# Expert stage: a limit of six on the gathers that GpSimd has in flight

## The chip, the cores and the metric

One Trainium2 chip, one of its cores. The metric is the device time of one execution in microseconds (us). The kernel before was timed in three runs: median 4110.63 us, lowest 4108.34 us, highest 4116.09 us.

## What is computed

The program runs a two-layer transformer on 256 context tokens and 256 latent tokens of width 1024, and then a second block of other mixers on the latent tokens. Each of the two layers ends in an expert step (PEER). Per token and head it picks 16 of 16384 experts by product keys, gathers one row of 1024 numbers of `u` and one of `v` for each, and sums:

```python
s = jnp.einsum('thpk,hpnk->thpn', q, keys)
s_top, i_top = lax.top_k(s, PEER_TOPK)
cand = s_top[:, :, 0, :, None] + s_top[:, :, 1, None, :]
cid = i_top[:, :, 0, :, None] * N_KEYS + i_top[:, :, 1, None, :]
best, pos = lax.top_k(cand.reshape(tc, PEER_HEADS, -1), PEER_TOPK)
eid = jnp.take_along_axis(cid.reshape(tc, PEER_HEADS, -1), pos, -1)
g = jax.nn.softmax(best.astype(jnp.float32), -1).astype(hb.dtype)
act = jax.nn.gelu(jnp.einsum('td,thed->the', hb, u[eid]), approximate=False)
return jnp.einsum('the,thed->td', g * act, v[eid])
```

There are 8 heads. The first layer does this for 512 tokens, four tiles of 128; the second for the 256 latent tokens, two tiles.

## The kernel before

`build` (line 2362) runs the stages one after the other. The change lies in `stage_peer` (line 1127), which `peer` (line 2195) calls once for each layer, after the stage that makes the queries `q_t`.

A **step** is one head of one tile of 128 tokens: 32 steps in the first layer, 16 in the second (`steps`, line 1161). A step needs 16 gathers of `u` rows and 16 of `v` rows. One gather fetches for each of the 128 partitions the row of its own expert: 128 rows of 4 KB, 512 KB together. All gathers are indirect DMAs that GpSimd issues, 1024 in the first layer and 512 in the second.

The engines share the work of a step in this way:

- VectorE picks the experts of step b + 2 (`pick`, lines 1274 to 1335; the last of it raises `chosen`), and takes the dot product of each `u` row with the token (line 1370, raises `dotted`), one as each gather lands (line 1368). After the second dot of step b it makes the weights of step b - 1 (`weigh`, line 1347, called on line 1372).
- ScalarE does the exponentials, the GELU of a step's 16 dots (line 1258) and sixteen diagonal matrices of the weights (line 1248, raises `diag_ready` after each fourth).
- TensorE multiplies each diagonal matrix with the `v` rows of its gather into the sum of the tile (line 1223). It waits for the landing of the gather (line 1219) and, each fourth time, for the diagonals (line 1221). After each second gather it raises `added`.
- GpSimd (lines 1172 to 1187) issues the gathers in one fixed order: in round b, for k from 0 to 15, first the `u` gather k of step b (line 1182), then the `v` gather k of step b - 1 (line 1187). Round 0 has `u` alone and the last round `v` alone.

The rows of `u` land in a ring of 8 slots in the weights' buffer, those of `v` in a ring of 8 slots of their own (`RING`, line 1131). So GpSimd waits for the dot product of the `u` gather eight before (`dotted`, line 1181) and for the sum with the `v` gather eight before (`added`, line 1186), and at the start of a round for the picks (`chosen`, line 1176). It doesn't wait for any landing. Each slot has a semaphore of its own (`landed`) that a gather raises by 16; `landing(step, k)` (line 1163) is the value at which the gather of that step and k has landed.

No other stage runs beside the expert stage, and the loads of weights start again after it, since `u` uses their buffer.

Of the kernel before, what the change touches and what calls it, by code (L numbers as in the profile page):

```python
# [52 lines left out]
@contextmanager  # L53
def stage(nc, name):

    with ExitStack() as ctx:
        st = Stage(nc, name, ctx)
        yield st
        for s in st.sems:
            nc.gpsimd.sem_clear(s)  # L60
        nc.all_engine_barrier()  # L61
# [1060 lines left out]
HEADS, TOPK, KEYS = 8, 16, 128  # L1122
# [4 lines left out]
def stage_peer(nc, name, h, n_tiles, q_t, k_t, u, v, iota, ident, layer, y, diag, slots, landed, landed0):  # L1127

    RING = TOPK // 2
    with stage(nc, name) as st:
        v_ring = st.sb("ring", [P, RING, D])
        u_ring = slots.rearrange("p s k n -> p (s k n)").rearrange("p (s d) -> p s d", d=D)
# [26 lines left out]
        steps = n_tiles * HEADS  # L1161

        def landing(step, k):

            return landed0 + 16 * (2 * step + k // RING + 1)

# [3 lines left out]
        with nc.Block() as block:  # L1170
            @block.gpsimd
            def _(pool):
                for b in range(steps + 1):
                    if b < steps:

                        pool.wait_ge(chosen, b + 1)
                    for k in range(TOPK):
                        if b < steps:
                            if b * TOPK + k >= RING:

                                pool.wait_ge(dotted, b * TOPK + k - RING + 1)
                            pool.indirect_dma_start(u_ring[:, k % RING, :], None, u, bass.IndirectOffsetOnAxis(ap=picks[:, b % 4, k:k + 1], axis=0)).then_inc(landed[k % RING], 16)  # L1182
                        if b:
                            if (b - 1) * TOPK + k >= RING:

                                pool.wait_ge(added, ((b - 1) * TOPK + k - RING) // 2 + 1)
                            pool.indirect_dma_start(v_ring[:, k % RING, :], None, v, bass.IndirectOffsetOnAxis(ap=picks[:, (b - 1) % 4, k:k + 1], axis=0)).then_inc(landed[RING + k % RING], 16)  # L1187

            @block.tensor
# [1005 lines left out]
def peer(nc, weights, name, layer, n_tiles, consts, a, keys_t, h, h_t, y, landed, landed0):  # L2195

    with ExitStack() as ctx:
        sb = buffers(nc, ctx)
        q_t = sb(f"{name}_q_t", [P, n_tiles, HALVES, P])
        stage_linear(nc, f"{name}_q", weights, h_t, token_tiles(n_tiles), q_t, feature=True)  # L2200
        stage_peer(nc, f"{name}_experts", h, n_tiles, q_t[:, :, :, :], keys_t[:, :, :], a["peer_u"].rearrange("l e d -> (l e) d"),
                   a["peer_v"].rearrange("l e d -> (l e) d"), consts["iota"][:, :], consts["ident"][:, :], layer, y,
                   h_t[:, :, :].rearrange("p c (i t) -> p (c i) t", t=P), weights.slots[:, :, :, :], landed, landed0)
# [245 lines left out]
```

## Time and profile before

| | |
|---|---|
| median of three runs | 4110.63 us |
| the profiled execution, its own time | 4116.32 us |
| its span, first to last instruction | 4114.5 us |
| gathers of the first layer | from 785.7 us on |
| gathers of the second layer | from 2611.5 us on |
| busy: TensorE / VectorE / ScalarE / GpSimd | 3216.7 / 1883.1 / 693.8 / 1444.5 us |
| software DMA queue (the gathers) | 805.40 MB, 48.4% of 16 engines' span |

The profile gives busy time for each engine, groups of instructions by line, what ended an engine's idle time, and for DMAs the time from the start of the issuing instruction to the landing. A gather shows on GpSimd (POOL) as one DMA_INDIRECT; the transfer goes on after it. Semaphore waits are not shown as busy time; a wait is seen as idle time ahead of the instruction, with what ended it. "issue" as what ended it means that the profile shows nothing that the engine waited for.

### The profile page before, as it was taken

To read this page: it belongs to the slowest core of one execution; us is meant where nothing else is said; L and a number is where in the kernel's file an instruction comes from. 1 tells how busy PE (TensorE), PEld (TensorE's weight loads), DVE (VectorE), ACT (ScalarE), POOL (GpSimd) and SP (SyncE) were. 2 spreads that over 40 slices of the span, in tenths; PEclk is the share of its full clock that TensorE was granted. 3 is DMA by queue.
4 is the path that set the end of the run, shared out by engine and by line. 5 is a ranking of instruction groups with operands and counts; after the bars stand their busy time and mean duration, and the time that the engine had idled before them with its cause. 6 is when DMAs were issued, how large, how long until landed. Compare 5 with 4: busy or idle time off the path is not lost. (4 is left out here: it accounts for less than half of the span.)

```text
span 4114.5 us, 27553 instructions
## 1 busy us (share of the span) xinstructions
PE 3216.7 (78%) x8452; PEld 1515.4 (37%) x8452; DVE 1883.1 (46%) x4661; ACT 693.8 (17%) x1660; POOL 1444.5 (35%) x1540
## 2 busy tenths in 40 slices
PE   6978976587878787787859696578787777888888
PEld 2343433233333333332324244333333253644563
DVE  1015523466666666666540263666666323313100
ACT  0011310022121212121110311121212112022100
POOL 0000000277777777777710000477777500000000
PEclk8989887799999999999979797799999989998999
DMA  5114121399999999999952142699999843423233
GB/s 178 63 55 160 62 93 43 137 419 420 419 419 418 413 416 415 411 420 405 419 195 70 55 164 102 241 420 419 419 420 416 337 125 108 139 97 123 104 140 113
DMA packets 355215, 1028.10 MB, mean 250 GB/s; under 512 B 53492, under 2 KB 58100, under 8 KB 355060
## 3 DMA queue, kind: packets, MB, share of 16 engines
q0 software_dynamic: 221184, 805.40, 48.4%
q1 hardware_dynamic: 131824, 217.57, 15.4%
q10 hardware_dynamic: 2068, 3.47, 0.3%
q8 instruction: 63, 1.03, 0.1%
q14 instruction: 76, 0.62, 0.0%
HBM read 1025.19 MB, written 1.15 MB: 249 GB/s over the span
## 5 line engine op out<-in xcount | busy, mean ns | idle before, releaser
L1223 PE MATMUL l_peer_experts_acc<-l_peer_experts_ring,h_t 128*128 128x512 f32 x3072 | 1521.3, 640 | 422.0 <-ACT h_t L1248 256.2
L1182 POOL DMA_INDIRECT weight_slots<-in_peer_u,l_peer_experts_picks x768 | 722.2, 940 | 1552.8 <-DVE l_peer_experts_picks L1335 1310.1
L1370 DVE SCALAR_TENSOR_TENSOR weight_slots<-weight_slots,l_peer_experts_h 128x1024 f32<-128x1024 f32 x768 | 937.4, 1221 | 619.5 <-DMA weight_slots<-in_peer_u,l_peer_experts_picks 619.4
L1223 PEld LDWEIGHTS l_peer_experts_acc<-l_peer_experts_ring,h_t 128*128 128x128 f32 x3072 | 585.2, 202 | 1328.5 <-issue 874.0
L1187 POOL DMA_INDIRECT l_peer_experts_ring<-in_peer_v,l_peer_experts_picks x768 | 722.1, 940 | 268.1 <-issue 201.3
L1248 ACT ACTIVATE h_t<-const_ident,l_peer_experts_wgt 128x128 f32<-128x128 f32 x768 | 229.5, 387 | 198.9 <-DVE l_peer_experts_wgt L1351 198.9
L190 PE MATMUL l_peer_q_acc<-h_t,weight_slots 128*128 128x512 f32 (+1 forms) x512 | 171.3, 499 | 5.3 <-DVEq L282 5.3
L190 PEld LDWEIGHTS l_peer_q_acc<-h_t,weight_slots 128*128 128x128 f32 x512 | 100.3, 196 | 75.9 <-issue 62.4
L1234 ACT ACTIVATE l_peer_experts_soft<-l_peer_experts_best,l_peer_experts_low 128x16 f32<-128x16 f32 x48 | 14.8, 307 | 659.3 <-DVE l_peer_experts_low L1314 659.3
L190 PE MATMUL b_mlp_acc<-weight_slots,b_up 128*128 128x512 f32 x256 | 113.1, 605 | 12.1 <-DVEq L282 12.1
L1258 ACT ACTIVATE l_peer_experts_gel<-l_peer_experts_dots 128x16 f32<-128x16 f32 x48 | 10.4, 216 | 642.4 <-DVE weight_slots L1370 642.3
L190 PE MATMUL b_mlp_acc<-b_h_t,weight_slots 128*128 128x256 f32 x512 | 112.5, 383 | 2.2 <-ACTq L268 2.2
L190 PEld LDWEIGHTS b_mlp_acc<-b_h_t,weight_slots 128*128 128x128 f32 x512 | 98.4, 192 | 16.1 <-ACTq L268 2.5
L190 PE MATMUL b_g_acc<-weight_slots,b_h_t 128*128 128x512 f32 x192 | 88.4, 615 | 12.1 <-ACTq L268 12.1
L209 DVE COPY l_peer_q_t<-l_peer_q_acc 128x512 f32 (+1 forms) x16 | 8.2, 553 | 174.9 <-PE l_peer_q_acc L190 174.9
L616 PE MATMUL l_ln_turned<-const_ident,h_tiles 128*128 128x128 f32 x80 | 19.7, 428 | 73.8 <-DVE h_tiles L595 73.8
L190 PEld LDWEIGHTS b_mlp_acc<-weight_slots,b_up 128*128 128x128 f32 x256 | 49.6, 194 | 75.1 <-issue 75.1
L1370 DVE DVE_READ_ACCUMULATOR weight_slots<-weight_slots,l_peer_experts_h 128x1 f32 x768 | 63.5, 83 | 0.0
L2331 DVE TENSOR_TENSOR b_up<-b_up 128x8192 f32<-128x8192 f32 x1 | 8.7, 8693 | 119.0 <-PEq L61 119.0
L190 PE MATMUL ab_qk_acc<-h_t,weight_slots 128*128 128x512 f32 x128 | 58.2, 619 | 5.3 <-DVEq L282 5.3
L1195 PE MATMUL l_peer_experts_scores<-l_keys_t,l_peer_q_t 128*128 128x128 f32 x192 | 32.2, 296 | 37.7 <-DVE l_peer_experts_picks L1335 33.3
L190 PE MATMUL b_xbc_acc<-b_h_t,weight_slots 128*128 128x256 f32 x256 | 58.4, 389 | 1.9 <-ACTq L268 1.9
(424 smaller groups left out, 3296.4 us busy)
## 6 DMA issues: line engine op xcount, KB each, us to landing
weight_slots<-in_w_mod SPq DMA_DIRECT2D x24, 2048.0 KB, 8.0
weight_slots<-in_w_in SPq DMA_DIRECT2D x20, 2048.0 KB, 7.9
weight_slots<-in_peer_wq SPq DMA_DIRECT2D x8, 2048.0 KB, 8.1
weight_slots<-in_w_mlp_up SPq DMA_DIRECT2D x8, 2048.0 KB, 7.8
weight_slots<-in_w_mlp_down SPq DMA_DIRECT2D x8, 2048.0 KB, 7.7
weight_slots<-in_peer_u,l_peer_experts_picks POOLq DMA_INDIRECT x768, 9.9
l_peer_experts_ring<-in_peer_v,l_peer_experts_picks POOLq DMA_INDIRECT x768, 9.9
weight_slots<-in_gla_w_in SPq DMA_DIRECT2D x6, 2048.0 KB, 7.8
```

The costliest lines, as they stand in the source:

```text
L190: last = nc.tensor.matmul(acc[0:rows, half, bank, col:col + cols], lhs, rhs, start=(b == 0 and k == 0), stop=(b == kb - 1 and k == KC - 1))
L209: ins = nc.vector.tensor_copy(dst, src)
L616: last = nc.tensor.transpose(ps[:, i % 4, k, :], src, ident)
L1182: pool.indirect_dma_start(u_ring[:, k % RING, :], None, u, bass.IndirectOffsetOnAxis(ap=picks[:, b % 4, k:k + 1], axis=0)).then_inc(landed ...
L1187: pool.indirect_dma_start(v_ring[:, k % RING, :], None, v, bass.IndirectOffsetOnAxis(ap=picks[:, (b - 1) % 4, k:k + 1], axis=0)).then_inc( ...
L1195: last = nc.tensor.matmul(sc[:, step % 2, i, :], q_t[:, t, 2 * head + i, :], k_t[:, 2 * head + i, :], start=True, stop=True)
L1223: last = nc.tensor.matmul(acc[:, c * BANK:(c + 1) * BANK], diag[:, step % 2 * TOPK + k, :], v_ring[:, k % RING, c * BANK:(c + 1) * BANK], ...
L1234: nc.scalar.activation(soft[:, p, :], best[:, :], ACT.Exp, bias=low[:, p:p + 1], accum_out=tot[:, p:p + 1]).then_inc(soft_out, 1)
L1248: scaled = nc.scalar.activation(diag[:, step % 2 * TOPK + k, :], ident, ACT.Copy, scale=wgt[:, step % 2, k:k + 1])
L1258: nc.scalar.activation(gel[:, b % 2, :], dots[:, b % 2, :], ACT.Gelu).then_inc(gelu_done, 1)
L1370: nc.vector.scalar_tensor_tensor(row, row, 1.0, hp[:, :], ALU.mult, ALU.mult, accum_out=dots[:, b % 2, k:k + 1]).then_inc(dotted, 1)
L2331: stage_ops(nc, "b_sq", lambda link: link(nc.vector.tensor_tensor(up[:, :, :], up[:, :, :], up[:, :, :], ALU.mult)))
```

## The change

A gather is issued only when the gather three before it of its own kind, `u` or `v`, has landed. In a round in which one kind alone is issued (the first and the last) it is the sixth before it. The gathers and their order stay as they are, and so do all other waits.

```diff
     RING = TOPK // 2
+    FLIGHT = 6
...
             @block.gpsimd
             def _(pool):
+                def landed_u(step, k):
+
+                    if k < 0:
+                        step, k = step - 1, k + TOPK
+                    if step >= 0:
+                        pool.wait_ge(landed[k % RING], landing(step, k))
+
+                def landed_v(step, k):
+                    if k < 0:
+                        step, k = step - 1, k + TOPK
+                    if step >= 0:
+                        pool.wait_ge(landed[RING + k % RING], landing(step, k))
+
                 for b in range(steps + 1):
+
+                    back = FLIGHT // 2 if 0 < b < steps else FLIGHT
                     if b < steps:
 
                         pool.wait_ge(chosen, b + 1)
...
                                 pool.wait_ge(dotted, b * TOPK + k - RING + 1)
+                            landed_u(b, k - back)
                             pool.indirect_dma_start(u_ring[:, k % RING, :], None, u, bass.IndirectOffsetOnAxis(ap=picks[:, b % 4, k:k + 1], axis=0)).then_inc(landed[k % RING], 16)
...
                                 pool.wait_ge(added, ((b - 1) * TOPK + k - RING) // 2 + 1)
+                            landed_v(b - 1, k - back)
                             pool.indirect_dma_start(v_ring[:, k % RING, :], None, v, bass.IndirectOffsetOnAxis(ap=picks[:, (b - 1) % 4, k:k + 1], axis=0)).then_inc(landed[RING + k % RING], 16)
```

## Rows read from the trace of the kernel before

**Rows 1.** The page: DMA busy tenths and GB/s in 40 equal slices.

```profile
DMA  5114121399999999999952142699999843423233
GB/s 178 63 55 160 62 93 43 137 419 420 419 419 418 413 416 415 411 420 405 419 195 70 55 164 102 241 420 419 419 420 416 337 125 108 139 97 123 104 140 113
```

**Rows 2.** Stretches: busy us (x instructions) by engine, PE clock, DMA share, GB/s.

```profile
1000.00:1400.00 400.00, 316.67 (x667) 124.66 (x666) 269.72 (x701) 81.67 (x212) 298.42 (x318) 0.94 1.02 418
1400.00:1800.00 400.00, 317.20 (x672) 125.61 (x671) 270.24 (x703) 83.73 (x214) 297.93 (x318) 0.94 1.02 415
...
2800.00:3200.00 400.00, 319.01 (x667) 125.64 (x668) 264.27 (x674) 78.72 (x208) 298.87 (x319) 0.94 1.03 419
```

**Rows 3.** Timeline of POOL: start us, us, line, [idle before <-releaser].

```profile
787.08 0.94 POOL L1182 DMA_INDIRECT weight_slots<-in_peer_u,l_peer_experts_picks  x1 [0.30 <-issue]
788.32 0.94 POOL L1182 DMA_INDIRECT weight_slots<-in_peer_u,l_peer_experts_picks  x1 [0.30 <-issue]
...
850.18 0.94 POOL L1182 DMA_INDIRECT weight_slots<-in_peer_u,l_peer_experts_picks  x1 [0.30 <-issue]
851.42 0.94 POOL L1187 DMA_INDIRECT l_peer_experts_ring<-in_peer_v,l_peer_experts_picks  x1 [0.30 <-issue]
```

**Rows 4.** The u gathers that start in 812-826, 850-900, 1050-1100 and 1200-1600 us.

```profile
L1182 POOL DMA_INDIRECT weight_slots<-in_peer_u,l_peer_experts_picks x6: 937/941/942, 812.8 to 825.3; - x6
...
DMA to landing us min/median/max: 6.1/6.2/7.7
...
L1182 POOL DMA_INDIRECT weight_slots<-in_peer_u,l_peer_experts_picks x21: 937/941/942, 850.2 to 899.9; - x21
...
DMA to landing us min/median/max: 7.7/7.8/7.9
...
L1182 POOL DMA_INDIRECT weight_slots<-in_peer_u,l_peer_experts_picks x21: 937/941/942, 1049.3 to 1099.2; - x21
...
DMA to landing us min/median/max: 9.8/9.9/10.9
...
L1182 POOL DMA_INDIRECT weight_slots<-in_peer_u,l_peer_experts_picks x159: 937/941/955, 1200.4 to 1599.5; - x159
...
DMA to landing us min/median/max: 9.3/10.4/11.5
```

**Rows 5.** POOL's waits over the whole span: us in total, times, longest us.

```profile
POOL weight_slots L1182 <- issue: 214.7, 705, 0.3
POOL l_peer_experts_ring L1187 <- issue: 201.3, 651, 3.2
POOL l_peer_experts_ring L1187 <- PE l_peer_experts_acc L1223: 66.2, 115, 2.8
POOL weight_slots L1182 <- DVE weight_slots L1370: 27.9, 61, 1.5
```

**Rows 6.** Waits for gathers of VectorE and of TensorE's weight load, whole span.

```profile
DVE weight_slots L1370 <- DMA weight_slots<-in_peer_u,l_peer_experts_picks: 619.4, 725, 2.2
PEld l_peer_experts_acc L1223 <- DMA l_peer_experts_ring<-in_peer_v,l_peer_experts_picks: 452.4, 376, 2.3
```

**Rows 7.** Timeline of DVE and POOL around the ninth gather: a dot, and the gather behind it.

```profile
794.66 1.22 DVE L1370 SCALAR_TENSOR_TENSOR weight_slots<-weight_slots,l_peer_experts_h 128x1024 f32<-128x1024 f32 x1
...
796.16 0.94 POOL L1182 DMA_INDIRECT weight_slots<-in_peer_u,l_peer_experts_picks  x1 [0.68 <-DVE weight_slots L1370]
```

**Rows 8.** Timeline of the end of the first layer's expert stage, all engines.

```profile
2067.15 1.22 DVE L1370 SCALAR_TENSOR_TENSOR weight_slots<-weight_slots,l_peer_experts_h 128x1024 f32<-128x1024 f32 x1 [1.27 <-DMA weight_slots<-in_peer_u,l_peer_experts_picks]
...
2068.39 29.60 PE L1223 MATMUL l_peer_experts_acc<-l_peer_experts_ring,h_t 128*128 128x512 f32 x68 [0.52 <-DMA l_peer_experts_ring<-in_peer_v,l_peer_experts_picks]
...
2098.03 1.02 ACT L1262 ACTIVATE y_tiles<-l_peer_experts_acc 128x1024 f32<-128x1024 f32 x1 [24.38 <-PE l_peer_experts_acc L1223]
```

**Rows 9.** The u gathers of 785-812 us (first layer) and of 2645-2700 us (second).

```profile
DMA to landing us min/median/max: 4.4/5.7/6.6
...
DMA to landing us min/median/max: 6.6/7.1/7.2
```

## The prediction

> **What bounds the kernel now.** I read the page first, for the stretches in which the change can act at all. The DMA slices show two plateaus at 9 tenths and 411 to 420 GB/s, slices 9 to 20 and 27 to 31 [rows 1]: the expert stages of the two layers. Outside them no gather is issued, so the change does nothing there.
>
> Then the table of stretches inside the plateaus [rows 2]. In 400 us TensorE is busy 317 us, VectorE 270, GpSimd 298; the DMA share is 1.02, so all 16 DMA engines are busy without a break. GpSimd issues 318 gathers in 400 us, 400 / 318 = 1.258 us for one; in the second layer 400 / 319 = 1.254 us.
>
> The timeline of GpSimd shows what it could do by itself: 0.94 us for a gather and 0.30 us to the next, about 1.24 us [rows 3]. From 850.2 to 1049.3 us it did just that, for 160 gathers (80 of each kind): 199.1 / 160 = 1.244 us [rows 4]. So GpSimd is ahead of the pace of 1.258 by only 0.014 us for each gather, and two limits lie side by side. The time to landing says which is the tighter one. It rises from 6.2 us at 812 us to 7.8 at 850, 9.9 at 1050 and 10.4 from 1200 on [rows 4]. A landing time that grows under a constant rate of issue is a backlog that grows: 9.9 - 7.8 = 2.1 us over 160 gathers is 0.013 us for each, so the DMA engines take 1.244 + 0.013 = 1.257 us for a gather. Two readings, one from the growth and one from the count, agree on 1.258. **The DMA engines are the bound**, by their work on 512 KB, and GpSimd is held back now and then where its rings are full: 66.2 us before 115 v gathers, waiting for TensorE's sums, and 27.9 us before 61 u gathers [rows 5]. The consumers are fed as things land: VectorE waits 619.4 us for u, the weight load 452.4 us for v [rows 6].
>
> **What the change does, and what each part costs.** No gather, byte or consumer changes. It adds one wait to nearly every gather and moves the start of gathers to a later time.
>
> *Does the limit bind?* With 10.4 us to landing and one gather each 1.258 us, 10.4 / 1.258 = 8.3 gathers are in flight now. Under the limit gather j + 6 starts when gather j has landed, so the landing time becomes 6 x 1.258 us less GpSimd's wake-up. For the wake-up the nearest row is one behind a dot: the dot ends at 794.66 + 1.22 = 795.88 us, the gather that waited for its slot starts at 796.16 us, 0.28 us later [rows 7]. A wake-up by a landing isn't in this trace; I take 0.28 us. So the landing time should settle at 7.55 - 0.28 = 7.3 us. Before, it passes that ahead of 850 us [rows 4]; from there on GpSimd stands at the new wait for almost every gather. In the second layer it is at 7.1 us around 2645 to 2700 us [rows 9], so the limit begins to bind a little later in that stage.
>
> *The number of waits.* In the first layer u has 10 in round 0 and 16 in each of 31 rounds, v has 13 in round 1 and 16 in each of 31: 506 + 509 = 1015. In the second, 250 + 253 = 503. Together 1518.
>
> *What a wait costs GpSimd when it is already met.* The first gathers of the stage wait for nothing but the one before and follow after 0.30 us; the first u gather of round 2, at 850.18 us, has two waits (picks and slot), the v gather behind it has a slot wait, and each follows after the same 0.30 us [rows 3]. So a second, met wait is 0, to within the 0.01 us of the rows. The far bound, a second gap of 0.30 us for each wait, would be 1.258 to 1.54 us and some 430 us in all; the row of a gather with two waits excludes it. I take 0. A met wait that cost 0.01 us would bring GpSimd to 1.254 us, still within the pace.
>
> *What it costs when it isn't met.* GpSimd stands still, and behind it on its queue is nothing but the later gathers; nothing else is issued there. What matters is whether the DMA engines run dry meanwhile. A gather that finds the queue empty lands 4.4 us after its start, the lowest of the first layer [rows 9]. With the wake-up, gather j + 6 could land 0.28 + 4.4 = 4.7 us after gather j has landed; it is due only 7.55 us after it. 2.9 us of queued work remain, more than two gathers. So the engines stay full, at 0 loss; the cover is gone only if the time to landing without a queue is above 7.3 us.
>
> *What goes away.* The waits for `added`, 66.2 us [rows 5], turn into waits for landings: u lands 3.1 us sooner after its issue, so weights, diagonals and sums come sooner after the issue too, and a ring slot is free before GpSimd wants it. As the engines behind were never dry (10.4 us against 4.4), that saves 0.
>
> *The end of the stage.* After the last u landing, the dot starts at 2067.15 us, 68 matmuls run from 2068.39 us for 29.60 us, and the sum is copied at 2098.03 us [rows 8]. The last u gather is the 1007th in the queue of the first layer in either kernel, and the DMA engines reach it at the same time. The tail of v gathers is held by ring slots as it is now. 0 again. The start, with u alone, has 4 to 6 in flight by the rows' landing times of 4.4 to 6.6 us, and the limit of that round is six: 0.
>
> The sum is 0 us, on the profiled execution's 4116.3 us, which is 5.7 us (0.14%) over the median of the runs, 4110.6 us. I carry the sum to the median: **4111 us**. About 0.2%, 8 us, is what a measurement of this kernel can tell from no change.
>
> **The rivals.**
>
> *Faster: fewer in flight make the DMA engines quicker.* The rows allow it as far as GpSimd's own pace, 1.244 us: (1.258 - 1.244) x 1518 = 21 us, 4090 us. For it speaks that all gathers of 850 to 1050 us ran at 1.244 us with 8 to 10 us to landing, whereas the later stretch with 10.4 us shows 1.258 us [rows 2, 4]. Against it speaks that this first stretch was filling the queue, and that its DMA pace with the growth taken into account is 1.257 us: the same at 8 us as at 10.4. The Trainium skill, "DMA: Bandwidth & Descriptors", section "Latency and other measured facts", has a rule that would make this rival true: HBM latency is 0.2 us on average and 2 us at high load, and a lighter load makes the fixed cost smaller. Here the rate stays at 415 to 418 GB/s, so the load is not lighter; the rule would shorten a landing, and the pace by rows is not set by that. Chance 0.08.
>
> *Slower: the time to landing is no queue but the transfer's own.* If at full rate a gather needed more than 7.3 us by itself, six in flight could not carry the pace, and every gather would wait for one that is still under way. With the 7.8 us of 850 to 900 us as the transfer's own time, one gather would take (7.8 + 0.28) / 6 = 1.347 us, 0.089 us more than now, x 1518 = 135 us: 4246 us. It decides from 7.3 us on. Against it: 6.2 us at 812 to 826 us with GpSimd at its full pace, and 7.1 us in the second layer for 50 us on end [rows 4, 9]. The same skill page, section "Anatomy of one DMA", speaks for it in kind: most of a fixed cost of about 2 us is the completion's receipt, and a wait for completion puts that into the chain of issues. By its formula a 512 KB gather takes an estimated 3.2 us; this case's row is 4.4, and both are below 7.3. Chance 0.07.
>
> *Slower: the new waits make GpSimd the bound.* Its margin is 0.014 us for each gather. If each wait cost 0.03 us, a tenth of its gap, the pace would be 1.274 us: 0.016 x 1518 = 24 us, 4135 us. The two-wait row speaks against it. Chance 0.04.
>
> *The limit does not bind*, because landings come sooner than I think: then nothing changes either, at 4111 us. It is inside the forecast's chance.
>
> **How the numbers follow.** The forecast has 0.81, the faster rival 0.08, the two slower ones 0.07 + 0.04. Faster by over 0.2%: 0.08; within: 0.81; slower: 0.11. The runs before spread from 4108 to 4116 us. The range is the forecast with that spread and with the two bounds that stay open within it, half of the faster rival's gain and some 0.005 us for each wait that is not quite hidden (8 us): 4101 to 4121 us. It leaves out most of both rivals, under 2 in 10.
>
> **What would show it.** Right: the time to landing at about 7.3 us from 850 us on, with DMA landings in place of "issue" and of TensorE's sums as what ends GpSimd's idle time; 318 gathers in 400 us and a DMA share of 1.02 as before; the end of the stages within 2 us. Wrong: fewer than 315 gathers in 400 us with a DMA share under 1 (the engines run dry), a gap over 0.30 us at met waits, or 321 and more gathers in 400 us (the engines became quicker).

## The result, and the profile after

**The kernel became slower.** Its median is 4143.26 us (4131.87 to 4152.16 us) against 4111.44 us (14 runs) for the kernel before, 31.8 us more. The ratio of the runs is 1.0066 with a 95% interval of 1.0049 to 1.0083, so +27 us, between 20 and 34; the text goes by the ratio. The forecast was no change at 4111 us; the measured time also lies outside its range. The ratios of experiments 1 to 4 leave out two executions that took about 11 ms, one of the kernel before and one of experiment 2.

The profiled execution took 4139.13 us, with a span of 4137.3 us, 22.8 us over that of before. The extra time is in the two expert stages. In the first layer the first gather starts at 784.2 us and the last dot at 2084.26 us, 1300.0 us later; before it was 785.7 to 2067.15 us, 1281.4 us [rows 8]. That is +18.6 us. The second layer, taken in the same way up to the landing of its last u gather, went from 634.5 to 644.0 us, +9.5 us. The other stages were 5 us shorter in this execution than in the one of before; the change does not touch them.

The page's DMA slices of after answer to [rows 1]:

```profile
DMA  5214131399999999999951142699999843423233
GB/s 177 71 59 146 62 111 44 141 417 408 408 409 407 407 418 408 407 408 407 415 220 61 63 163 102 228 408 419 406 407 409 355 149 104 138 103 121 103 138 115
```

The tenths look the same: 9 all along. The GB/s line tells the difference, 406 to 409 in most slices of the plateaus where it was 411 to 420 in all but one (405). The table of stretches of after, with the columns of [rows 2]:

```profile
1000.00:1400.00 400.00, 317.25 (x660) 124.40 (x659) 266.80 (x690) 81.69 (x212) 292.41 (x314) 0.92 1.01 410
1400.00:1800.00 400.00, 317.01 (x671) 123.93 (x669) 266.27 (x691) 77.25 (x197) 292.44 (x313) 0.95 1.02 410
2800.00:3200.00 400.00, 314.04 (x655) 122.42 (x656) 264.93 (x681) 78.89 (x207) 292.27 (x313) 0.94 1.02 410
```

Now 313 or 314 gathers start in 400 us, where it was 318 or 319: 1.277 us for each instead of 1.258. The DMA share is still 1.01 to 1.02. A share that is averaged over 400 us does not show that the engines run short; the gathers and the GB/s do.

The landing of the u gathers that start in 850 to 900 us and in 1200 to 1600 us, of after, as in [rows 4]:

```profile
L1199 POOL DMA_INDIRECT weight_slots<-in_peer_u,l_peer_experts_picks x20: 933/937/940, 849.5 to 897.8; - x20
...
DMA to landing us min/median/max: 6.4/6.7/7.5
...
L1199 POOL DMA_INDIRECT weight_slots<-in_peer_u,l_peer_experts_picks x156: 932/937/948, 1200.7 to 1598.0; - x156
...
DMA to landing us min/median/max: 5.1/6.7/8.0
```

So the limit binds: 6.7 us to landing where it was 7.8 and 10.4. And yet GpSimd's waits of after, over the whole span as in [rows 5], hardly name the landings:

```profile
POOL l_peer_experts_ring L1205 <- issue: 247.6, 701, 3.0
POOL weight_slots L1199 <- issue: 223.4, 711, 0.7
POOL l_peer_experts_ring L1205 <- PE l_peer_experts_acc L1241: 23.3, 35, 2.7
POOL weight_slots L1199 <- DVE weight_slots L1388: 20.6, 38, 2.3
POOL l_peer_experts_ring L1205 <- DMA l_peer_experts_ring<-in_peer_v,l_peer_experts_picks: 12.0, 10, 1.8
POOL weight_slots L1199 <- DMA weight_slots<-in_peer_u,l_peer_experts_picks: 9.0, 10, 1.9
```

The two rows for landings make 21 us. They are so small because a landing comes 0.75 us ahead of the start that waited for it (worked out below), when GpSimd is still busy with the gather just before. The waits for `added` fell from 66.2 to 23.3 us, as foreseen. What grew is "issue" ahead of the v gathers: 247.6 us in 701 gaps, of which 701 x 0.30 = 210 us are the usual gap. Some 30 of the other 37 us lie in 13 long ones, up to 3.0 us, in which GpSimd waits for nothing that the profile shows. The timeline of GpSimd (POOL) of after shows one, at the 212th gather of the first layer:

```profile
1054.26 0.94 POOL L1205 DMA_INDIRECT l_peer_experts_ring<-in_peer_v,l_peer_experts_picks  x1 [0.30 <-issue]
1055.50 0.93 POOL L1199 DMA_INDIRECT weight_slots<-in_peer_u,l_peer_experts_picks  x1 [0.31 <-issue]
1059.12 0.93 POOL L1205 DMA_INDIRECT l_peer_experts_ring<-in_peer_v,l_peer_experts_picks  x1 [2.68 <-issue]
1060.35 0.93 POOL L1199 DMA_INDIRECT weight_slots<-in_peer_u,l_peer_experts_picks  x1 [0.30 <-issue]
```

The gap is 2.68 us instead of 0.30, a **pause** of 2.4 us. Counted from the first gather of a stage, such a pause stands ahead of the 114th gather and then ahead of each 98th: 10 in the first layer, 4 in the second ahead of its last u gather (a fifth lies among the last v gathers). From one pause of the first layer to the next the gathers after take 125.3 to 125.8 us. In before the same 98 gathers take 122 to 126 us, 123.7 on the mean, and the timeline of before has no pause at the 212th gather; it has one at the 898th:

```profile
1051.83 0.94 POOL L1182 DMA_INDIRECT weight_slots<-in_peer_u,l_peer_experts_picks  x1 [0.30 <-issue]
1053.08 0.94 POOL L1187 DMA_INDIRECT l_peer_experts_ring<-in_peer_v,l_peer_experts_picks  x1 [0.30 <-issue]
...
1917.58 0.94 POOL L1182 DMA_INDIRECT weight_slots<-in_peer_u,l_peer_experts_picks  x1 [0.30 <-issue]
1921.74 0.94 POOL L1187 DMA_INDIRECT l_peer_experts_ring<-in_peer_v,l_peer_experts_picks  x1 [3.22 <-issue]
```

At the 898th gather the sum that frees its slot came only at 1920.09 us by the trace's semaphores, after the gather was due; the gather starts 1.6 us behind it, where 0.26 us is the least for a gather that a sum released. So a part of a pause shows before the change too, at a place where GpSimd had just been held. That the others are there out of sight is shown by experiment 1. The trace also records the wait instructions, which the views leave out: before, the wait ahead of the gather that starts at 1170.51 us ran at 1161.92 us, 8.6 us or about seven gathers earlier. GpSimd's sequencer is far ahead of the gathers that it hands over, and a stop of 2.4 us uses up lead, not time. After, such a wait runs about 0.5 us after the start of the gather just before its own: the limit takes the lead away. (A queue depth of 8 for GpSimd stands in the Trainium skill, "Advanced Engine Details and Errata", section "Engine Queue Depths"; the lead of seven agrees with it.)

That makes a pause visible; what it costs is told by the landings behind it. The time to landing of single gathers of after: those that start at 1055.5 us, ahead of the pause, and at 1059.1, 1060.4 and 1061.6 us, behind it:

```profile
DMA to landing us min/median/max: 6.7/6.7/6.7
...
DMA to landing us min/median/max: 4.3/4.3/4.3
...
DMA to landing us min/median/max: 5.6/5.6/5.6
...
DMA to landing us min/median/max: 6.3/6.3/6.3
```

They land at 1062.2, 1063.4, 1066.0 and 1067.9 us: gaps of 1.2, 2.5 and 1.9 us, and 1.24 us again from there on, with 6.3 us to landing. Three gaps that should be 3.7 us are 5.7: this pause costs 2.0 us. The trace has the landings behind the other pauses too: six gaps from each pause on, less 1.244 us for each gap, make 0.8 to 2.5 us, 26.6 us for all fourteen. That agrees with the +27 us of the ratio: 1.9 us for a pause, 2.4 less the 0.5 below.

**The theory.** GpSimd pauses for 2.4 us every 98 gathers, and a wait for a landing six gathers back exposes it. A gather needs 6.2 to 6.3 us to land at the full rate, and under the limit the landing time settles at 6.7 us, so the DMA engines have work for some 0.5 us of the pause and run short for the rest. The rivals: **A**, six in flight are too few throughout, so the loss lies in the whole stage and not at the pauses; **B**, the new waits themselves take time on GpSimd, met or not; **C**, an exposed pause costs its 2 us however many gathers are in flight.

### The profile page after: what moved, and what is told of

It is laid out like the page before. It is cut to its first block and busy times, and to the rows that moved or that the text cites. A ratio compares the mean times of both kernels' runs of the same rounds, so it can differ in the third digit from the quotient of the medians.

```text
span 4137.3 us, 29011 instructions
## 1 busy us (share of the span) xinstructions
PE 3220.5 (78%) x8452; PEld 1512.3 (37%) x8452; DVE 1883.2 (46%) x4661; ACT 693.6 (17%) x1660; POOL 1438.6 (35%) x1540
## 5 line engine op out<-in xcount | busy, mean ns | idle before, releaser
L1205 POOL DMA_INDIRECT l_peer_experts_ring<-in_peer_v,l_peer_experts_picks x768 | 719.2, 936 | 289.6 <-issue 247.6
L1276 ACT ACTIVATE l_peer_experts_gel<-l_peer_experts_dots 128x16 f32<-128x16 f32 x48 | 10.4, 216 | 649.3 <-DVE weight_slots L1388 649.2
L415 PE MATMUL gla_mod<-weight_slots,silu_c 128*2 128x512 f32 x128 | 58.7, 613 | 0.0
```

What stands on the lines that cost most here:

```text
L415: ins = self.nc.tensor.matmul(self.banks[i % len(self.banks)][0:2, :], self.silu_c[:, k, :], self.weights.slots[:, slot, k, :], start=(k = ...
L1276: nc.scalar.activation(gel[:, b % 2, :], dots[:, b % 2, :], ACT.Gelu).then_inc(gelu_done, 1)
```

## The experiments

**1. All the new waits, none that binds.** The wait is for the gather eight back, whose slot the existing waits already ask for.

```diff
-                    back = FLIGHT // 2 if 0 < b < steps else FLIGHT
+                    back = RING
```

> Every gather waits for the landing of the one eight before it of its own kind, which the ring's own waits (dotted, added) already imply: the same number of wait instructions, but no limit. Theory (a pause of GpSimd of about 2.4 us ahead of every 98th gather is hidden by the lead that its sequencer has over the gathers, and a wait for a landing six gathers back takes that lead away): the lead is kept, so 0 to +3 us against before, no pause over 1 us at gathers 113, 211, ... and about 10 us to landing. Rival A (six in flight are too few for the DMA engines all along): the same, 0. Rival B (the 1518 added wait instructions cost by themselves): +20 to +30 us against before, as with the change.

Measured: 4114.98 us against 4114.61 us before on the same chip, ratio 1.0007 (0.9993 to 1.0021). The landing time of 1200 to 1600 us is 10.2 us, as before. The pauses are hidden but for three. They are still there: in this run nearly every gather has a wait instruction of its own, and in the trace the one behind the 212th gather runs at 1044.16 us, 2.93 us after the one before it, where 0.54 us is usual. The 212th gather itself starts at 1048.35 us, 0.30 us after the end of the one before it. The same 2.93 us stand at the 408th, 604th, 800th and 996th gather; at the other five of the first layer the step is longer, as a wait for a sum falls into it. So GpSimd's sequencer stops for 2.4 us whether or not a limit binds, and its lead covers the stop. The new waits on GpSimd's queue cost nothing where they are met, and B falls.

**2 to 4. The limit with holes.** `marked` names ten gathers around each 98th. In the second run the limit is lifted for the ten around the pause, in the third it holds for those ten alone, in the fourth it holds for ten that lie half way between two pauses.

```diff
+                def marked(b, k, v):
+                    return any(p - 8 <= number(b, k, v) <= p + 1 for p in range(113, 2 * steps * TOPK, 98))
...
-                            landed_u(b, k - back)
+                            if not marked(b, k, 0):
+                                landed_u(b, k - back)
...
-                            landed_v(b - 1, k - back)
+                            if not marked(b, k, 1):
+                                landed_v(b - 1, k - back)
```

The third has `if marked` in place of `if not marked`; the fourth has that too, and a range that begins at 64 instead of 113.

> The limit of six as in the change, but without its waits for the ten gathers around each 98th one (from eight before the 114th, 212th, ... of a stage to one behind), a tenth of all. Theory: GpSimd's sequencer gets its lead back just where it is needed, the pauses of 2.4 us vanish from its timeline, and at least 20 of the change's 27 us come back: 0 to +8 us against before, with 6.7 to 7.5 us to landing as with the change. Rival A: nine tenths of the gathers are still limited, so +20 to +27 us against before. Rival B: nine tenths of the waits are still there, +20 to +27 us.

> The limit of six for those ten gathers around each 98th one alone, none for the other nine tenths. Theory: the pauses show again at the 114th, 212th, ... gather, and as the ten limited gathers have first drawn the time to landing down to about 7 us, each of the 14 costs the DMA engines 1.5 to 2 us: +15 to +28 us against before. Rival A: a tenth of the change's cost, +3 us. Rival B: a tenth, +3 us.

> As many limited gathers, ten in 98, but midway between those places (around the 65th, 163rd, ... gather of a stage). Theory: the time to landing is drawn down in the same way, but no pause falls there, so 0 to +5 us against before. Rival A: the same as where the ten lie at the 98th gather, whatever that is. Rival B: +3 us.

| limit of six | us | ratio to before | gathers in 1000 to 1400 us | u to landing, 1200 to 1600 us, median |
|---|---|---|---|---|
| nowhere (before, beside these runs) | 4114.61 | | 318 | 10.4 us |
| all but ten around each pause | 4114.70 | 1.0008 (0.9992 to 1.0023) | 317 | 6.7 us |
| only those ten | 4138.07 | 1.0058 (1.0042 to 1.0074) | 313 | 7.6 us |
| only ten half way between | 4113.21 | 1.0000 (0.9986 to 1.0013) | 317 | 7.9 us |

The two columns on the right are from the profiles, for the first line from that of [rows 2, 4]. The table of stretches of the three kernels, in this order:

```profile
1000.00:1400.00 400.00, 319.44 (x671) 126.19 (x670) 269.68 (x702) 81.69 (x212) 295.93 (x317) 0.93 1.02 416
...
1000.00:1400.00 400.00, 315.39 (x656) 123.06 (x655) 266.35 (x693) 81.69 (x212) 292.60 (x313) 0.93 1.01 409
...
1000.00:1400.00 400.00, 319.74 (x674) 126.73 (x673) 270.53 (x703) 80.39 (x211) 296.94 (x317) 0.93 1.02 415
```

Nine tenths of the limit cost nothing, with the landing time at 6.7 us as after; the tenth at the pauses costs nearly the whole loss, and a tenth elsewhere nothing. That falls against A. The timeline of GpSimd at the 212th gather, with the limit lifted there and with it only there:

```profile
1056.18 0.94 POOL L1212 DMA_INDIRECT weight_slots<-in_peer_u,l_peer_experts_picks  x1 [0.31 <-issue]
1057.71 0.94 POOL L1219 DMA_INDIRECT l_peer_experts_ring<-in_peer_v,l_peer_experts_picks  x1 [0.59 <-issue]
1058.98 0.94 POOL L1212 DMA_INDIRECT weight_slots<-in_peer_u,l_peer_experts_picks  x1 [0.33 <-issue]
...
1054.13 0.93 POOL L1212 DMA_INDIRECT weight_slots<-in_peer_u,l_peer_experts_picks  x1 [0.30 <-issue]
1057.74 0.93 POOL L1219 DMA_INDIRECT l_peer_experts_ring<-in_peer_v,l_peer_experts_picks  x1 [2.67 <-issue]
```

In the first no gap is longer than 0.59 us; in the second the pause is back. Ten gathers without the limit are enough for the sequencer to get its lead. The DMA engines tell the same in short stretches; the table of stretches from 1054 us on of after, and then of the kernel with the limit lifted:

```profile
1054.00:1059.00 5.00, 3.98 (x9) 1.35 (x8) 3.24 (x7) 0.22 (x1) 1.87 (x2) 1.00 1.03 420
1059.00:1064.00 5.00, 1.49 (x4) 0.38 (x2) 3.42 (x11) 0.44 (x2) 3.73 (x4) 0.98 0.87 306
1064.00:1069.00 5.00, 4.02 (x5) 1.85 (x6) 2.01 (x8) 4.98 (x16) 3.75 (x4) 0.50 0.93 311
```

```profile
1054.00:1059.00 5.00, 3.97 (x8) 1.35 (x8) 3.18 (x7) 0.21 (x1) 3.47 (x5) 1.00 1.03 422
1059.00:1064.00 5.00, 0.51 (x1) 0.50 (x2) 3.52 (x12) 1.93 (x7) 3.77 (x5) 0.94 1.03 416
1064.00:1069.00 5.00, 5.00 (x9) 1.96 (x8) 3.83 (x13) 4.14 (x11) 3.76 (x5) 0.72 1.03 417
```

In after they fall to 306 and 311 GB/s for ten microseconds behind the pause, a share of 0.87 and 0.93; with the lead kept they stay at 416 and more.

**5. Eight in flight.**

```diff
-    FLIGHT = 6
+    FLIGHT = 8
```

> The limit at eight in flight, four of each kind, waits for every gather as in the change. Theory (a pause costs only what the queue behind it does not cover): the pauses of 2.4 us stay in GpSimd's timeline at the 114th, 212th, ... gather, since the waits still hold the sequencer's lead down, but the time to landing is about 8 x 1.2475 - 0.75 = 9.2 us against some 6.2 us that a gather needs at the full rate, so 3 us are covered: 0 to +8 us against before. Rival C (an exposed pause costs its 2.4 us whatever the queue): +20 to +27 us as with six.

Measured: 4115.46 us against 4118.37 us before on that chip, ratio 0.9991 (0.9981 to 1.0001). The pause at the 212th gather is exposed all the same, in the timeline of GpSimd; below it the times to landing of the gathers that start at 1057.0, 1060.6 and 1061.9 us:

```profile
1057.00 0.94 POOL L1199 DMA_INDIRECT weight_slots<-in_peer_u,l_peer_experts_picks  x1 [0.30 <-issue]
1060.62 0.94 POOL L1205 DMA_INDIRECT l_peer_experts_ring<-in_peer_v,l_peer_experts_picks  x1 [2.68 <-issue]
...
DMA to landing us min/median/max: 9.2/9.2/9.2
...
DMA to landing us min/median/max: 6.8/6.8/6.8
...
DMA to landing us min/median/max: 6.8/6.8/6.8
```

Here the landing time falls from 9.2 to 6.8 us at the pause, by just the 2.4 us of the pause, and stays above the 6.3 us that a gather needs: landings at 1066.2, 1067.4 and 1068.7 us, 1.2 us apart. With 9.2 - 6.3 = 2.9 us of queued work the pause is covered. The gaps at the fourteen pauses (1.3 to 3.0 us, less 0.30 each) still make 27 us of idle time on GpSimd, and the kernel is no slower for it, so C falls. Over 1200 to 1600 us the median is 8.1 us to landing, below the 9.2 of the expectation: after each pause it starts from 6.8 and climbs again. What tells this kernel from the one after is the queued work at the pause.

**6. Four in flight.**

```diff
-    FLIGHT = 6
+    FLIGHT = 4
```

> The limit at four, two of each kind: it measures what one gather needs by itself. By the prediction's figure (4.4 us from issue to landing and 0.28 us to wake GpSimd) four in flight carry (4.4 + 0.28) / 4 = 1.17 us for one, still the full rate, so only the pauses and little cover: +27 to +40 us against before. By the landing times seen at three and four in flight (5.2 us) and the 0.75 us between a landing and the start of the sixth gather behind it with the change: (5.2 + 0.75) / 4 = 1.49 us for one, 0.23 us more than now for 1518 gathers, +350 us against before.

Measured: 4670.65 us, ratio 1.1344 (1.1321 to 1.1367), +553 us, more than any of the expectations. GpSimd's waits and the landing of the u gathers of 1200 to 1600 us:

```profile
POOL weight_slots L1199 <- DMA weight_slots<-in_peer_u,l_peer_experts_picks: 340.7, 304, 3.8
POOL l_peer_experts_ring L1205 <- DMA l_peer_experts_ring<-in_peer_v,l_peer_experts_picks: 285.7, 271, 2.0
```

```profile
L1199 POOL DMA_INDIRECT weight_slots<-in_peer_u,l_peer_experts_picks x122: 932/936/940, 1201.8 to 1598.0; - x122
...
DMA to landing us min/median/max: 4.9/5.7/6.6
```

Now the waits for landings are there by name, 626 us of them. One gather takes 1.63 us: (5.7 + 0.75) / 4 = 1.61, with 0.75 us from a landing to the start of the gather that waited for it. In the trace the wait for a landing is an instruction of its own, and from its end to the start of the gather it is 0.72 us in the median of 564 gathers that it held up. A gather needs 5.7 us even with only three others under way. The 4.4 us of the first gathers into an empty queue, on which one expectation was built, is no measure of it, and 5.2 us was still too low.

**7. What the pause counts.** Gathers for 64 partitions instead of 128, at most two in flight, so that every pause shows. The v ring is cleared once, ahead of the picks.

```diff
-    FLIGHT = 6
+    FLIGHT = 2
...
-pool.indirect_dma_start(u_ring[:, k % RING, :], None, u, bass.IndirectOffsetOnAxis(ap=picks[:, b % 4, k:k + 1], axis=0))
+pool.indirect_dma_start(u_ring[0:64, k % RING, :], None, u, bass.IndirectOffsetOnAxis(ap=picks[0:64, b % 4, k:k + 1], axis=0))
```

> What the pauses count. Each gather fetches the rows of the first 64 partitions alone (the other 64 tokens of each tile get no expert rows: v's ring is zeroed once, u's dots there are of stale data), and the limit is two, one of each kind, so that no lead hides a pause. If the pause comes with every 98th DMA instruction, it stands again at the 114th, 212th, ... gather. If it comes with the entries that a gather puts into the DMA queues (half as many rows, so 4 row entries and a closing one for each DMA engine in place of 8 and one), the first comes at about the 205th gather (1024 / 5 against 1024 / 9 = 113.8) and the distance grows likewise, to 175 or more. The time is not compared: each gather waits for the one two before it, some 2.5 us a gather, near +1900 us.

One run, 5651.58 us. Neither expectation came; the timeline of GpSimd has the first pause ahead of the 129th gather:

```profile
1071.31 0.90 POOL L1199 DMA_INDIRECT weight_slots<-in_peer_u,l_peer_experts_picks  x1 [2.03 <-DMA weight_slots<-in_peer_u,l_peer_experts_picks]
1072.97 0.90 POOL L1205 DMA_INDIRECT l_peer_experts_ring<-in_peer_v,l_peer_experts_picks  x1 [0.77 <-DMA l_peer_experts_ring<-in_peer_v,l_peer_experts_picks]
1078.53 0.90 POOL L1199 DMA_INDIRECT weight_slots<-in_peer_u,l_peer_experts_picks  x1 [4.66 <-issue]
```

The next are 113 gathers apart (the 242nd, 355th, 468th and so on). With whole gathers it was the 114th and then each 98th. The pause doesn't count gathers alone, which would leave 98, and doesn't count rows alone, which would come near to 196. It isn't time either: with four in flight, at 1.63 us for a gather, the gaps of over 2.6 us stand at the 114th, 212th and so on as with six. Nor is it instructions of GpSimd's queue: the trace has 31 separate wait instructions in the first layer before the change and 1008 after it, and the 898th gather, where the gap before stands, has one after as well. With whole and with half gathers the first stretch is 15 gathers longer than the later ones (113 and 98, 128 and 113). What the pause counts, and why GpSimd stops, stays open; two in flight were not run with whole gathers.

No version here is faster than the kernel before; eight in flight is the only limit that costs nothing over the whole stage, and its ratio cannot be told from no change.

## Why the prediction was wrong

**Right.** The limit binds, from 850 us on. The landing time settles near what was foreseen, 6.7 us for 7.3: the term that was off is GpSimd's wake-up, taken as 0.28 us from the row behind a dot [rows 7]. From a landing to the start of the gather it is 0.75 us: 6 x 1.245 - 6.7. The row of 0.28 us is that of a wait which the gather itself carries; the wait for a landing is an instruction ahead of it. A met wait costs 0, as taken from the row of the gather with two waits [rows 3], and experiment 1 bears it out for all of them at once. The `added` waits fell by two thirds, to no gain. The end of the stage is unchanged; the timeline of after answers to [rows 8]:

```profile
2084.26 1.22 DVE L1388 SCALAR_TENSOR_TENSOR weight_slots<-weight_slots,l_peer_experts_h 128x1024 f32<-128x1024 f32 x1 [1.28 <-DMA weight_slots<-in_peer_u,l_peer_experts_picks]
...
2085.51 29.60 PE L1241 MATMUL l_peer_experts_acc<-l_peer_experts_ring,h_t 128*128 128x512 f32 x68 [0.51 <-DMA l_peer_experts_ring<-in_peer_v,l_peer_experts_picks]
...
2115.14 1.02 ACT L1280 ACTIVATE y_tiles<-l_peer_experts_acc 128x1024 f32<-128x1024 f32 x1 [24.39 <-PE l_peer_experts_acc L1241]
```

From the last dot to the copy it is 30.88 us in both kernels.

**Right in its sum, not in its kind: the pace of 1.258 us.** The prediction took the growth of the landing time for a backlog that grows by 0.013 us with each gather, by the DMA engines' work on 512 KB. The u gathers of before that start in 900 to 954, 956 to 1023 and 1024 to 1050 us show that it grows in steps:

```profile
DMA to landing us min/median/max: 7.9/7.9/8.0
...
DMA to landing us min/median/max: 8.7/8.7/8.8
...
DMA to landing us min/median/max: 9.8/9.8/9.8
```

Between the steps it grows by 0.002 to 0.003 us for each gather, so an estimate of the engines' own pace is 1.247 us; fifteen steps of 0.7 to 1.0 us in the first layer make the rest. Each landing with a step comes 1.7 to 2.3 us behind the start of an 8 KB load of instructions in the trace (queue q14). As 14 of the 29 such loads between 850 and 2050 us leave no step, that the loads cause them is not shown.

**The step that failed** is "What it costs when it isn't met", where "2.9 us of queued work remain". It failed twice.

- Its number. It took 4.4 us for a gather, from gathers that found the queue empty, where 6.2 us stood in [rows 4] for gathers at the full pace, and 0.28 us for 0.75. With the measured values 7.47 - (6.2 + 0.75) = 0.5 us of cover remain, not 2.9. The figure of the start of a stream was used for its middle. Had it been right, the pause would have cost nothing: in experiment 5 a cover of 2.9 us does just that.
- Its question. It asked only whether GpSimd comes back in time from the new wait, and said that behind the wait "on its queue is nothing but the later gathers". It did not ask what that queue's lead was hiding. The pause had left its mark in a row already read: [rows 5] give a longest "issue" of 3.2 us ahead of a v gather, where the row for the u gathers has 0.3. An idle stretch with no releaser, ten times its usual length, was passed over.

The kernel is slower than the forecast for neither reason that the rivals gave. The rival with GpSimd as the bound came near the measured time at 4135 us, but by another mechanism: it put 0.03 us on each of 1518 waits, and these are free. The rival of a landing time that is the transfer's own has a true core: a gather needs 6.2 us of the 7.3 from which that rival decides. At six in flight it doesn't decide, since between the pauses landings follow each other at 1.24 us; at four it does, at +553 us.

The sign named for a wrong forecast came out half: fewer than 315 gathers in 400 us did, a DMA share under 1 did not show in 400 us, only in stretches of five. Of the signs of a right forecast, landings in place of "issue" did not come though the limit binds, since the wait ends while GpSimd is still busy.

## What to carry to other kernels

A wait for a landing on the queue that issues the transfers takes away the lead of its sequencer, and with it the cover of anything that stops the sequencer now and then. Ask how much queued work is left, using the landing time at the full rate and not that of the first transfers, and set it against the longest stop in the trace, not the mean one. Look for idle rows of an engine without a releaser that are longer than the rest: they show what is hidden elsewhere.

## What the runs showed of the hardware that was not expected

- GpSimd stops for 2.4 us ahead of every 98th gather of 128 rows (the 114th at first), of every 113th with 64 rows (the 129th at first). It shows on GpSimd only where the sequencer has no lead; with the lead the trace's wait instructions show it (experiment 1).
- The time to landing of a 512 KB gather is not a queue alone. Its median between 1200 and 1600 us is 5.7 us with four in flight, 6.7 with six, 8.1 with eight and 10.4 without a limit; the first gather of a stage, into an empty queue, lands after 4.4 us. Four in flight give 324 GB/s in 1000 to 1400 us, six give 410, eight 415.
- By the formula for a fixed and a variable part in the Trainium skill, "DMA: Bandwidth & Descriptors", section "Anatomy of one DMA — SWDGE (gpsimd) path", an estimated 3.2 us would do for 512 KB. The trace has 4.4 us into an empty queue and 6.2 at the full rate, so the measurement decides. A depth of queue worked out from the formula would come out too small: by it four in flight are enough, (3.2 + 0.75) / 4 = 0.99 us for one gather, where experiment 6 has 1.63.
